# Weight stream of a hybrid encoder: eight single-tile slots replaced by paired slabs, four raw and two split

### What is the reference?

```python
def reference(x, mem, ...):
    mem_n = rmsnorm(mem, mem_norm_g)
    h = x                                            # (1, 256, 2048)
    for layer in range(2):
        j = layer // 2
        xn = rmsnorm(h, tok_norm_g[layer])
        if layer == 0:
            mix, q_mem = deltanet_mixer(xn, dn_w_in[j], ...)     # w_in 2048 x 6704
        else:
            mix, q_mem = spatial_gating_mixer(xn, gm_w_in[j], ...)   # w_in 2048 x 3584
        mo = memory_attention(q_mem, mem_n, mem_w_kv[layer])     # w_kv 2048 x 1024
        h = h + jnp.concatenate([mix, mo], axis=-1) @ tok_w_out[layer]   # 2048 x 2048
        hn = rmsnorm(h, ffn_norm_g[layer])
        h = h + jnp.square(jax.nn.relu(hn @ ffn_w1[layer])) @ ffn_w2[layer]  # 2048 x 8192 x 2048
    return rmsnorm(h, final_norm_g)
```

### What does the change do?

The unit of hand-over becomes the slab of two tiles. `raw` has four slabs, `w_hi` and `w_lo` have two slabs each and lie beside `raw`. One transfer brings a slab, one copy and one subtraction split it. A raw slab is free again when it has been split; the split of slab s waits until TensorE has used slab s-2. The semaphores `slab_used` and `slabs_split` start at 2 and 4, so that the waits keep positive values. The code around it is as before.

```diff
@@ -23,7 +45,6 @@
 NB = 512
 KT = D // P
 SLABS = 8
-SLOTS = 8
 EPS = 1e-6
 LEVELS = (2, 4, 8, 16, 32, 64)
 HALF = P // 2
@@ -138,11 +159,9 @@
     with ctx:
 
         cst = sb(ctx, "cst", [P, C_ALL])
-        w_hi = sb(ctx, "w_hi", [P, SLOTS, NB], F32R)
-        over_raw = ExitStack()
-        w_lo = sb(over_raw, "w_lo", [P, SLOTS, NB], F32R)
-        over_raw.close()
-        raw = sb(ctx, "raw", [P, SLOTS, NB])
+        raw = sb(ctx, "raw", [P, 4, 2, NB])
+        w_hi = sb(ctx, "w_hi", [P, 2, 2, NB], F32R)
+        w_lo = sb(ctx, "w_lo", [P, 2, 2, NB], F32R)
         xT_hi = sb(ctx, "xT_hi", [P, KT, SEQ], F32R)
         xT_lo = sb(ctx, "xT_lo", [P, KT, SEQ], F32R)
         h = sb(ctx, "h", [P, 2, D])
@@ -243,10 +262,10 @@
         ones = cst[:, C_ONE:C_ONE + P]
 
 
-        landed = [sem(f"raw_landed{i}") for i in range(SLOTS)]
+        landed = [sem(f"raw_landed{i}") for i in range(4)]
         hi_ready = sem("hi_ready")
-        tiles_split = sem("tiles_split")
-        tile_used = sem("tile_used")
+        slabs_split = sem("slabs_split")
+        slab_used = sem("slab_used")
         result_drained = [sem("result_drained0"), sem("result_drained1")]
         aux_filled = [sem(f"aux_filled{i}") for i in range(4)]
         aux_drained = [sem(f"aux_drained{i}") for i in range(4)]
@@ -271,7 +290,7 @@
 
         def result(e, B):
 
-            e.wait_ge(tile_used, B * 16 + 16)
+            e.wait_ge(slab_used, B * 8 + 10)
 
         def norm_known(e, r):
 
@@ -279,7 +298,7 @@
 
         def slab_done(e, t):
 
-            e.wait_ge(tile_used, 2 * t + 2)
+            e.wait_ge(slab_used, t + 3)
 
         def residual(e, R):
 
@@ -316,14 +335,14 @@
         def _(sp):
             def load(w, k0, n0, B, s):
 
-                for kt in (2 * s, 2 * s + 1):
-                    if isinstance(k0, int):
-                        rows = w[k0 + kt * P:k0 + (kt + 1) * P]
-                    else:
-                        rows = w[bass.ds(k0 + kt * P, P)]
-                    if not (isinstance(B, int) and 16 * B + kt < SLOTS):
-                        sp.wait_ge(tile_used, B * 16 + (kt + 1 - SLOTS))
-                    sp.dma_start(raw[:, kt % SLOTS], rows[:, bass.ds(n0, NB)]).then_inc(landed[kt % SLOTS], 16)
+                if isinstance(k0, int):
+                    rows = w[k0 + s * 256:k0 + (s + 1) * 256]
+                else:
+                    rows = w[bass.ds(k0 + s * 256, 256)]
+                src = rows[:, bass.ds(n0, NB)].rearrange("(k p) n -> p k n", p=P)
+                if not (isinstance(B, int) and 8 * B + s < 4):
+                    sp.wait_ge(slabs_split, B * 8 + (s + 1))
+                sp.dma_start(raw[:, s % 4], src).then_inc(landed[s % 4], 16)
 
             def stream(w, n0, B, count):
                 if count == 1:
@@ -380,12 +399,9 @@
             for part in (PART_A, PART_B):
                 for n in range(4):
                     for p in part:
-                        for k in range(2):
-                            slot = (2 * t + k) % SLOTS
-                            sp.wait_ge(tile_used, 2 * t + k + 1 - SLOTS)
-                            row = (2 * p + k) * P
-                            sp.dma_start(raw[:, slot], tok_w_out[0][row:row + P, n * NB:(n + 1) * NB]
-                                         ).then_inc(landed[slot], 16)
+                        sp.wait_ge(slabs_split, t + 1)
+                        sp.dma_start(raw[:, t % 4], tok_w_out[0][p * 256:(p + 1) * 256, n * NB:(n + 1) * NB]
+                                     .rearrange("(k p) n -> p k n", p=P)).then_inc(landed[t % 4], 16)
                         t += 1
             stream_ffn(0)
             stream(gm_w_in[0], MIX, B_GM, 1)
@@ -412,23 +428,24 @@
 
         @block.tensor
         def _(pe):
+            pe.sem_inc(slab_used, 2)
+
             def slab(B, s, R, parity, kt0, act_hi, act_lo, first, last):
 
+                pe.wait_ge(slabs_split, B * 8 + (s + 5))
                 for k in range(2):
                     kt = kt0 + k
-                    slot = (2 * s + k) % SLOTS
-                    pe.wait_ge(tiles_split, B * 16 + (2 * s + k + 1))
                     start = first and k == 0
                     for m in range(2):
                         if start:
                             pe.wait_ge(result_drained[m], R + 1)
                         acc = banks[2 * parity + m][:]
                         tokens = slice(m * P, (m + 1) * P)
-                        pe.matmul(acc, act_hi[:, kt, tokens], w_hi[:, slot], start=start, stop=False)
-                        pe.matmul(acc, act_hi[:, kt, tokens], w_lo[:, slot], start=False, stop=False)
-                        mm = pe.matmul(acc, act_lo[:, kt, tokens], w_hi[:, slot], start=False,
+                        pe.matmul(acc, act_hi[:, kt, tokens], w_hi[:, s % 2, k], start=start, stop=False)
+                        pe.matmul(acc, act_hi[:, kt, tokens], w_lo[:, s % 2, k], start=False, stop=False)
+                        mm = pe.matmul(acc, act_lo[:, kt, tokens], w_hi[:, s % 2, k], start=False,
                                        stop=last and k == 1)
-                    mm.then_inc(tile_used, 1)
+                mm.then_inc(slab_used, 1)
 
             def proj_block(B, R, parity, fill=None, between=None):
 
@@ -848,10 +865,9 @@
         def _(act):
             def split(B, s):
 
-                for kt in (2 * s, 2 * s + 1):
-                    slot = kt % SLOTS
-                    act.wait_ge(landed[slot], B * 32 + 16 * (kt // SLOTS + 1))
-                    act.activation(w_hi[:, slot], raw[:, slot], ACT.Copy).then_inc(hi_ready, 1)
+                act.wait_ge(landed[s % 4], B * 32 + 16 * (s // 4 + 1))
+                act.wait_ge(slab_used, B * 8 + (s + 1))
+                act.activation(w_hi[:, s % 2], raw[:, s % 4], ACT.Copy).then_inc(hi_ready, 1)
 
             def head(B):
                 for s in range(2):
@@ -1237,6 +1253,7 @@
 
         @block.vector
         def _(dve):
+            dve.sem_inc(slabs_split, 4)
             for m in range(2):
                 dve.sem_inc(result_drained[m], 2)
             for b in range(4):
@@ -1244,11 +1261,10 @@
 
             def split(B, s):
 
-                for kt in (2 * s, 2 * s + 1):
-                    slot = kt % SLOTS
-                    dve.wait_ge(hi_ready, B * 16 + (kt + 1))
-                    dve.tensor_tensor(w_lo[:, slot], raw[:, slot], w_hi[:, slot].bitcast(F32), ALU.subtract
-                                      ).then_inc(tiles_split, 1)
+                dve.wait_ge(hi_ready, B * 8 + (s + 1))
+                dve.wait_ge(slab_used, B * 8 + (s + 1))
+                dve.tensor_tensor(w_lo[:, s % 2], raw[:, s % 4], w_hi[:, s % 2].bitcast(F32), ALU.subtract
+                                  ).then_inc(slabs_split, 1)
 
             def head(B):
                 for s in range(2):
```

### Where does the old version spend its time?

How to read it: one execution, slowest core, us unless ns; L and a number is a source line. 1 busy time by engine, 2 the same in 40 slices (tenths; PEclk the granted TensorE clock), 3 DMA queues, 4 the chain that set the end, 5 groups by cost and what they waited for, 6 DMA issues and landing times. The chain is left out here.

```text
span 2559.8 us, 37471 instructions
## 1 busy us (share of the span) xinstructions
PE 2486.8 (97%) x12019; PEld 2070.6 (81%) x12019; DVE 1506.7 (59%) x2334; ACT 1186.4 (46%) x2057; POOL 210.2 (8%) x160
## 2 busy tenths in 40 slices
PE   8999899899899999999999999999999999999998
PEld 6888688688688888888888888888888888888886
DVE  4645855955856666555665555555665555565554
ACT  4544433433423545444544445554544444444443
POOL 0000320420330000000000000000000000000000
PEclk9989989989999999999999999999999999999999
DMA  7637323323304666666666666656666666666654
GB/s 241 178 104 193 107 62 101 104 61 91 107 18 124 182 187 184 185 187 189 185 188 182 187 187 205 171 161 190 200 185 184 183 188 187 190 185 184 184 187 160
DMA packets 227808, 414.69 MB, mean 162 GB/s; under 512 B 27212, under 2 KB 29149, under 8 KB 227549
## 3 DMA queue, kind: packets, MB, share of 16 engines
q1 hardware_dynamic: 227677, 412.91, 54.4%
HBM read 410.71 MB, written 2.10 MB: 161 GB/s over the span
## 5 line engine op out<-in xcount | busy, mean ns | idle before, releaser
L1250 DVE TENSOR_TENSOR w_lo<-raw,w_hi 128x512 fp32r<-128x512 f32 x1536 | 1089.0, 733 | 645.0 <-ACT w_hi L854 642.9
L854 ACT ACTIVATE w_hi<-raw 128x512 fp32r<-128x512 f32 x1536 | 931.0, 631 | 776.5 <-DMA raw<-in_ffn_w 607.5
L427 PE MATMUL pair<-w_hi,xT_hi 128*128 128x512 f32 x2048 | 823.6, 402 | 24.4 <-DVE w_lo L1250 18.2
L429 PE MATMUL pair<-w_hi,xT_lo 128*128 128x512 f32 x2048 | 805.9, 394 | 0.0
L428 PE MATMUL pair<-w_lo,xT_hi 128*128 128x512 f32 x2048 | 805.7, 393 | 0.0
L427 PEld LDWEIGHTS pair<-w_hi,xT_hi 128*128 128x128 f32 x2048 | 390.5, 191 | 106.7 <-DVE w_lo L1250 13.7
L429 PEld LDWEIGHTS pair<-w_hi,xT_lo 128*128 128x128 f32 x2048 | 389.4, 190 | 83.6
L428 PEld LDWEIGHTS pair<-w_lo,xT_hi 128*128 128x128 f32 x2048 | 390.7, 191 | 77.7 <-issue 0.7
L427 PE MATMUL pair<-w_hi,hid_hi 128*128 128x512 f32 x1024 | 406.8, 397 | 0.0
L428 PE MATMUL pair<-w_lo,hid_hi 128*128 128x512 f32 x1024 | 405.9, 396 | 0.0
L429 PE MATMUL pair<-w_hi,hid_lo 128*128 128x512 f32 x1024 | 405.9, 396 | 0.0
(11 more groups left out here) (204 smaller groups left out, 1275.5 us busy)
## 6 DMA issues: line engine op xcount, KB each, us to landing
raw<-in_ffn_w SPq DMA_DIRECT2D x1024, 256.0 KB, 3.0
raw<-in_dn_w_in SPq DMA_DIRECT2D x208, 256.0 KB, 2.8
raw<-in_tok_w_out SPq DMA_DIRECT2D x128, 256.0 KB, 3.1
raw<-in_gm_w_in SPq DMA_DIRECT2D x112, 256.0 KB, 2.9
raw<-in_mem_w_kv SPq DMA_DIRECT2D x64, 256.0 KB, 3.0
r<-in_mem SPq DMA_DIRECT2D x2, 1024.0 KB, 7.4
h<-in_x SPq DMA_DIRECT2D x2, 1024.0 KB, 6.5
out<-xn_late SPq DMA_DIRECT2D x4, 512.0 KB, 3.9
```

Of the source, the lines that this page charges most:

```text
L427: pe.matmul(acc, act_hi[:, kt, tokens], w_hi[:, slot], start=start, stop=False)
L429: mm = pe.matmul(acc, act_lo[:, kt, tokens], w_hi[:, slot], start=False, stop=last and k == 1)
L854: act.activation(w_hi[:, slot], raw[:, slot], ACT.Copy).then_inc(hi_ready, 1)
L1250: dve.tensor_tensor(w_lo[:, slot], raw[:, slot], w_hi[:, slot].bitcast(F32), ALU.subtract).then_inc(tiles_split, 1)
```

### How fast was the old version?

| | |
|---|---|
| median of three runs | 2560.07 us (2560.07 to 2561.6) |
| the profiled execution | 2561.6 us, span 2559.8 us, granted clock 0.98 |
| TensorE matmul busy | 2486.8 us, 97% |
| VectorE busy | 1506.7 us, 59% |
| ScalarE busy | 1186.4 us, 46% |
| GpSimd busy | 210.2 us, 8% |
| DMA | 414.69 MB, mean 162 GB/s |
| `w_lo` subtractions (VectorE) | 1536, 1089.0 us, mean 733 ns |
| `w_hi` copies (ScalarE) | 1536, 931.0 us, mean 631 ns |

### What was predicted before the run?

TensorE was taken to set the pace, with splitting off the path; losses of 25 us (loop), 63 us (DeltaNet) and 7 us (attention, gMLP) sum to 95 us. Predicted 2655 us, range 2590 to 2750.

### Did it help?

Run time went up by 2.7%.

The changed kernel takes 2630.3 us (median; 2628.83 to 2632.0), the kernel before 2560.07 us (2558.97 to 2561.6) beside it. The ratio is 1.027, 95% interval 1.026 to 1.029: 70 us more.

What follows compares the result with a forecast made beforehand.

Steps and rivals of the forecast that it cites:

- Bound: Feed-forward stretch: TensorE sets the pace, 2.72 us a slab; splitting is off the path, so halving its operations gains nothing.
- The loop: About 560 slabs outside DeltaNet: release-to-ready loop 2.74 to 2.89 us against 2.72, costing 5 to 48 us, likeliest 25.
- Beside DeltaNet: Steps beside DeltaNet: stage operations queue behind a waiting split; 0.7 us for each of 90 steps, 63 us.
- the window in which the forecast counted some 75 steps: Window beside DeltaNet: some 75 steps of about 4.5 us, VectorE busy 3.0 us in each, 1.5 not splitting.
- the forecast chain of 4.5 us: A step beside DeltaNet: 2.7 us + 1.5 us + about 0.3 us of handovers, equal to TensorE's own time.
- The mechanism itself: Beside DeltaNet: ScalarE and VectorE work in order, so a stage's operations queue behind a split awaiting the slab in progress.
- Attention and gMLP: Attention and the gMLP: 7 us lost together.
- The sum: Whole kernel: 25 us loop, 63 us beside DeltaNet, 7 us attention and gMLP, 95 us slower.
- The other side: Shorter fused operations, loop under 2.72 us, room beside DeltaNet, no early weight waits: 2550 us; chance of faster 0.04.

### Why the time was forecast well and its parts were not

The kernel became 70 us slower (2630.3 for 2560.07 us), because the change lets only one slab be split ahead of the one in use and gates and hands over whole slabs. The split of a slab may start only when TensorE has used the slab two back; copy, subtraction and hand-overs then take 2.74 us, as long as the 2.72 us of matmuls that they have to hide behind, so whatever delays ScalarE or VectorE delays TensorE. Two runs show it from both sides. With the fused transfer, copy and subtraction kept and four slabs of slots given back, the kernel took 2567.2 us. With the small buffers kept (four tiles of split weights) and the handling by the tile given back, it took 2564.43 us. About 31 of the 70 us come from one operation that the gate exposes: GpSimd's squaring in the MLPs, which holds up a subtraction of VectorE by 1 us.

**Bound.** The prediction said that TensorE sets the pace of the kernel before and that splitting is off the path, so that fewer and larger operations gain nothing. Right: VectorE's splitting fell from 1089.0 to 977.4 us and ScalarE's from 931.0 to 813.9 us, and the fused operations with the old buffers gained nothing: 7.5 us over the kernel before.

**The loop.** It forecast 2.74 to 2.89 us from the end of one slab's matmuls to the start of the slab two later, against 2.72, and so 5 to 48 us, likeliest 25, over the slabs outside DeltaNet. The sum of the loop was right, at its lower end: the trace has 0.20 us from the start of the next slab to the copy, 1.06 for the copy, 0.03, 1.22 for the subtraction and 0.23 us until the matmul, together 2.74. Copy and subtraction came out 0.10 and 0.07 us shorter than forecast, and the waking of TensorE, for which the forecast had no row and took 0.05 to 0.2 us, came out longer. A plain block of eight slabs lost 0.2 to 0.5 us of 21.76, and it lost nothing once two copies and two subtractions overlapped behind the same gate. But the loop was counted for all of some 560 slabs. In the MLPs' second multiplication a slab of matmuls takes 2.81 us already in the kernel before, so those 255 slabs lost 2.9 us in all, and these only where a squaring falls at the start.

**What was missed.** GpSimd squares the hidden activations in 1.89 us at the start of a block, and a subtraction that runs beside it takes 2.20 instead of 1.22 us. The kernel before had that too (there a tile's subtraction beside the squaring took 2.10 to 2.17 us where the median is 0.69), hidden behind the slabs split ahead; in the changed kernel it hits the slab that TensorE waits for. With GpSimd's squaring cut to 16 of 1024 columns the changed kernel took 2598.65 us, 32 us less, and 31 of those lay in the MLPs. That is the largest single part of the 70 us and no term of the sum was for it. Whichever of the two begins later is lengthened: with the tiles handled one by one, each of the 32 squarings began 0.10 to 0.14 us after a subtraction, and the squarings took 2.31 to 2.35 us for 1.89 while those subtractions kept their 0.69 us. The Trainium skill, page SBUF — State Buffer, sections "Who interferes with whom" and "Summary: rules for kernel authors", says that a VectorE instruction with two inputs in SBUF contends with a GpSimd instruction that reads SBUF, and that the later one is blocked until the first has finished. Both operations are of those kinds, and the trace agrees to within 0.13 us: 1.11 us side by side, 0.98 us longer.

**Beside DeltaNet.** The step that failed: 0.7 us lost in each of 90 steps of 4.5 us, 63 us. The 64 steps beside the two repeated DeltaNet groups lost 8.1 us, 0.13 us each; together with the last group and the output projection, 96 slabs lost 14.2 us. A step is not 4.5 us long but 6.0 (386.4 us for 64): the window in which the forecast counted some 75 steps holds 59. The mean step was so set 1.5 us too short, and the forecast chain of 4.5 us fits into the real one. The mechanism itself, a stage's own operations queued behind a split that waits, is in the trace. ScalarE, timeline, before and then changed, at the same step, and then TensorE in the changed kernel:

```profile
357.56 2.06 ACT L1062 ACTIVATE r<-aux 128x512 f32<-128x512 f32 x4 [1.49 <-PE aux L447]
359.49 2.21 ACT L854 ACTIVATE w_hi<-raw 128x512 fp32r<-128x512 f32 x4
```

```profile
365.10 1.06 ACT L870 ACTIVATE w_hi<-raw 128x1024 fp32r<-128x1024 f32 x1 [2.09 <-PE pair L446]
366.06 2.04 ACT L1078 ACTIVATE r<-aux 128x512 f32<-128x512 f32 x4
```

```profile
367.23 3.76 PE L594 MATMUL aux<-r 128*128 128x64 f32 x32 [0.42 <-ACT r L1078]
```

Before, the stage's copies started as soon as TensorE had made their input. Now a split that waited for the slab in progress stands ahead of them in ScalarE's program, and TensorE waits 0.42 us for the copies; such steps went from 8.20 to 8.71 us. They took 8.20 us again with four slabs of slots and the fused operations, which takes the gate away and leaves the long copy, and 8.29 us with the small buffers handled by the tile. With the chain behind the gate shortened by two copies and two subtractions a slab, but the gate kept, they took 8.80 us and the 64 steps lost 6.9 of the 8.1 us. With the handling by the tile the 64 steps together lost nothing. In the other steps beside DeltaNet the cause was not followed one by one.

**Attention and gMLP.** 7 us were forecast. The gMLP projection alone lost 7.7 us and the attention stretch 3.5. In two of the gMLP blocks the second slab takes about 3.5 us instead of 2.72, with the small squaring too, and the trace shows a second operation that the depth used to hide: ScalarE loads a table before the block's result is drained. Changed kernel, ScalarE and the first matmul of the slab that follows:

```profile
1625.63 1.06 ACT L870 ACTIVATE w_hi<-raw 128x1024 fp32r<-128x1024 f32 x1 [1.77 <-PE pair L446]
1626.71 1.28 ACT L895 ACT_TABLE_LOAD   x1
1628.00 1.27 ACT L895 ACTIVATE vg<-pair,rstd 128x512 f32<-128x512 f32 x2
1629.16 1.06 ACT L870 ACTIVATE w_hi<-raw 128x1024 fp32r<-128x1024 f32 x1
...
1631.62 0.47 PE L444 MATMUL pair<-w_hi,xT_hi 128*128 128x512 f32 x1 [0.52 <-DVE w_lo L1266]
```

In the next block the same two drains stand there without the load, and the second slab takes 2.79 us. Against that block the two slabs lose about 1.4 us of the 7.7 to the load; no run removed it.

**The sum.** 25 + 63 + 7 = 95 us were forecast for 70 us. In their place stand, from the traces, 31 us for the squaring, 14 for DeltaNet with the last group and the output projection, 3.5 for the stretch with the attention, and about 20 for all other slabs, the gMLP among them, which is what those stretches lost with the squaring made small. That the total came near is luck: the DeltaNet term, four times too large, stood in for the squaring that had no term.

**The other side.** That the loop stays under 2.72 us and early waits for weights vanish was held to give 2550 us. The early waits did vanish: up to 120 us ScalarE's copies waited 21.6 us for weights of the memory projection before, and none of their idle time ends with one in the changed kernel. But the loop did not stay under 2.72 us, the copies waited for TensorE instead, and the first 40 slabs lost 3.9 us.

### What carries over to other kernels?

A double buffer is judged by the chain from release to ready against the time of the one unit that is in use meanwhile, and then by what can delay that chain: 2.74 against 2.72 us leaves no room, and a single operation that takes 1 us longer once a block is paid nearly in full. The unit counts more than the bytes: the same SBUF cut into four units instead of two, each released and handed over by itself, cost 0.18%, not 2.7%. Before the depth of a buffer is cut, look in the old trace for the slowest instance of each operation in the chain, not its mean or median (here up to 2.17 us beside the squaring, against a median of 0.69), and for rare operations between them on the same engine, such as the table load: the depth hid both.

### What did the runs show of the hardware?

VectorE's subtraction of two SBUF operands beside GpSimd's multiplication on SBUF is lengthened by nearly the whole overlap when the multiplication began first: 1.22 to 2.20 us for an overlap of 1.11 us, 1.29 to 2.42 us for two tiles and 1.28 us. When the subtraction began first, it kept its 0.69 us and the multiplication grew from 1.89 to 2.34 us for an overlap of 0.58 us.

A table load on ScalarE before the first drain of a gMLP block took 1.28 us.

One ScalarE copy of 1024 columns takes 1.06 us where a lone one of 512 takes 0.63, and the subtraction 1.22 for 0.69.

A slab of matmuls with the hidden activations takes 2.81 us and one with the normed input 2.72 us, in both kernels, at the same shapes and a granted clock of 1.00 in windows of both stretches (2.4 GHz); why was not looked into.
